# Key weights of the gated heads: eight pitched blocks in DRAM laid out as eight whole pieces

## What was changed

The host no longer transposes: `w_kg` stays (8, 128, 272), so that block k is one piece of 128 x 272 numbers, 139,264 bytes, and its rows of 1088 bytes follow each other without a gap. The kernel's load reads `w_kg[k]` in place of `w_kg[:, k, :]`. Source values, destination, place in the queue and semaphore are the same.

```diff
                         if k == 0:
                             sp.dma_start(wcols[:], io["wcols"]).then_inc(wcols_landed, 16)
-                        sp.dma_start(kgraw[:, k, :], io["w_kg"][:, k, :]).then_inc(kgw_landed[k], 16)
+                        sp.dma_start(kgraw[:, k, :], io["w_kg"][k]).then_inc(kgw_landed[k], 16)
...
     kg = np.concatenate([w_in[:, COL_KG:COL_KG + 256], w_in[:, COL_GK:COL_GK + RANK]], axis=1)
-    w_kg = np.ascontiguousarray(kg.reshape(KT, P, 272).transpose(1, 0, 2))
+    w_kg = np.ascontiguousarray(kg.reshape(KT, P, 272))
```

## What the kernel has to compute

```python
proj = h @ w_in
q_g, k_g, v_g, g_g, gk_lr, q_s, k_s, v_s = jnp.split(proj, split_points(), axis=-1)
...
gk = (jax.nn.log_sigmoid((gk_lr @ w_gk_up + b_gk).astype(jnp.float32)) / GLA_GATE_NORMALIZER)
```

## Baseline

| | us |
|---|---|
| median of 3 runs | 394.38 |
| lowest and highest run | 393.50, 395.52 |
| the profiled execution's own time | 394.25 |
| its span on the slowest core | 392.5 |
| spans of the eight cores | 389.4 to 392.5 |
| TensorE (PE) busy in the span | 382.4 |

### Profiler output for the unedited kernel

How to read it: one execution, slowest core, us unless ns; L and a number is a source line. 1 busy time by engine, 2 the same in 40 slices (tenths; PEclk the granted TensorE clock), 3 DMA queues, 4 the chain that set the end, 5 groups by cost and what they waited for, 6 DMA issues and landing times.

```text
span 392.5 us, 5694 instructions; the slowest of 8 cores (389.4 to 392.5 us)
## 1 busy us (share of the span) xinstructions
PE 382.4 (97%) x2081; PEld 316.7 (81%) x2081; DVE 266.0 (68%) x331; ACT 255.3 (65%) x403; POOL 2.4 (1%) x15
## 2 busy tenths in 40 slices
PE   8999988999999999999999999999999999999996
PEld 7987866888999898787676777888887888888885
DVE  2657036853932256636999964986478999999863
ACT  4467588586822115046787899797588997776761
POOL 2000000000000000000000000000000000000000
PEclk9999999999999999999999999999999999999999
DMA  7995946663833222048953315999999999999901
GB/s 204 293 331 202 277 154 144 231 214 122 256 114 105 103 83 78 2 164 267 301 181 107 109 55 159 298 333 343 329 333 315 337 339 345 311 332 340 326 7 53
DMA packets 24442, 84.39 MB, mean 215 GB/s; under 512 B 2856, under 2 KB 4192, under 8 KB 24288
## 3 DMA queue, kind: packets, MB, share of 16 engines
q1 hardware_dynamic: 24256, 83.51, 64.9%
q10 hardware_dynamic: 160, 0.53, 0.8%
HBM read 83.50 MB, written 0.53 MB: 214 GB/s over the span
## 4 chain that ended last, share of the span: by engine, by line
PE 82%; DMA 6%; SPq 5%; ACT 4%; issue 1%; DVE 1%; ACTq 0%; DVEq 0%
PE ps_all L488 24%; PE ps_all L490 23%; PE ps_all L489 23%; DMA xn<-x_n 6%; PE ps_all L523 4%; PE ps_all L742 2%; PE ps_all L769 2%; SPq L430 2%; SPq L426 1%; ACT whi L938 1%; SPq L405 1%; PE ps_all L871 1%; SPq L414 1%; ACT pre L985 1%; ACT xn L943 1%
## 5 line engine op out<-in xcount | busy, mean ns | idle before, releaser
L1291 DVE TENSOR_TENSOR wlo<-raw,whi 128x1024 fp32r<-128x1024 f32 x128 | 149.9, 1224 | 32.1 <-ACT whi L938 31.9
L938 ACT ACTIVATE whi<-raw 128x1024 fp32r<-128x1024 f32 x124 | 122.3, 1055 | 3.1 <-DMA raw<-weights 3.1
L488 PE MATMUL ps_all<-whi,hTb_hi 128*128 128x512 f32 x104 | 41.0, 394 | 0.0
L490 PE MATMUL ps_all<-wlo,hTb_hi 128*128 128x512 f32 x104 | 40.6, 390 | 0.0
L489 PE MATMUL ps_all<-whi,hTb_lo 128*128 128x512 f32 x104 | 40.5, 389 | 0.0
L488 PE MATMUL ps_all<-whi,xhi 128*128 128x512 f32 (+1 forms) x96 | 37.1, 387 | 2.5 <-DVE wlo L1291 1.8
L489 PE MATMUL ps_all<-whi,xlo 128*128 128x512 f32 (+1 forms) x96 | 36.6, 381 | 0.0
L490 PE MATMUL ps_all<-wlo,xhi 128*128 128x512 f32 (+1 forms) x96 | 36.6, 381 | 0.0
L488 PE MATMUL ps_all<-whi,mhi 128*128 128x512 f32 x64 | 27.2, 425 | 0.0
L488 PE MATMUL ps_all<-xhi,whi 128*128 128x512 f32 x64 | 25.5, 399 | 0.0
L490 PE MATMUL ps_all<-wlo,mhi 128*128 128x512 f32 x64 | 25.1, 392 | 0.0
(11 more groups left out here) (221 smaller groups left out, 738.9 us busy)
## 6 DMA issues: line engine op xcount, KB each, us to landing
raw<-weights SPq DMA_DIRECT2D x128, 512.0 KB, 11.6
xn<-x_n SPq DMA_DIRECT2D x15, 512.0 KB, 5.5
xraw<-x_t SPq DMA_DIRECT2D x7, 512.0 KB, 10.4
kgraw<-w_kg SPq DMA_DIRECT2D x8, 136.0 KB, 10.0
xn<-mem_n SPq DMA_DIRECT2D x2, 512.0 KB, 8.7
mraw<-mem_t SPq DMA_DIRECT2D x1, 1024.0 KB, 5.8
xraw<-x_t SPq DMA_DIRECT2D x2, 256.0 KB, 3.4
rb<-rstd_row ACTq DMA_DIRECT2D x1, 512.0 KB, 6.6
```

The lines of the kernel that those rows point to most:

```text
L488: pe.matmul(dst, s_hi, m_hi, start=first, stop=False, skip_group_check=True)
L490: return pe.matmul(dst, s_hi, m_lo, start=False, stop=last, skip_group_check=True)
L938: act.activation(w_hi_of(p)[:], raw[RAW_SLOT[p][0]][:], ACT.Identity).then_inc(hi_made["act"], 1)
L1291: dve.tensor_tensor(w_lo_of(p)[:], raw[RAW_SLOT[p][0]][:], w_hi_of(p)[:].bitcast(F32), ALU.subtract).then_inc(lo_made["dve"], 1)
```

## Forecast, written ahead of the run

TensorE, busy 97% of the span, bounds the kernel, with an opening paced by transfers. The profiled 394.25 us minus a term of 0 gave about 394.3 us, no effect (0.78); range 392.3 to 396.0 us.

## On the chip

The kernel needs nearly the same time, 0.27% less.

The changed kernel takes 394.06 us in the median of 21 runs; the kernel before, run as often beside it, 395.17 us. The ratio is 0.9973, with a 95% interval from 0.996 to 0.9986: a gain of about 1.1 us, somewhere between 0.6 and 1.6. It is small, and the interval keeps it clear of no effect. The forecast was 394.3 us and no effect; the time lies in the range and within 0.5%, but the term that was set to zero was not zero.

The account below looks back on a forecast made before the run.

Parts of the forecast that it names:

- the term that was set to zero: Opening: DMA time over the key weights' 1.114 MB; change taken as 0, with ends -1.9 and +2.4 us.
- a transfer stage whose time passes to the end: Opening, slowest core: a microsecond of transfer time saved or lost before 34 us moves ScalarE's squares by a microsecond.
- spans follow the start of `gt`: Cores 3 and 0: gate's `gt` starts 3.1 us apart, and their spans differ by 3.1 us as well.
- no later wait of any size takes a gain back: After the opening: TensorE's later waits are too small to undo transfer time saved before 34 us.
- No transfer changes its form: Key-weight loads: 1024 packets of 1088 bytes remain; packets from 512 bytes to 2 KB still 1336.
- The rival of merged packets: Key-weight loads: rows merge into long packets, at most down to 393.4 us; chance 0.05.
- 328 per fully busy engine: Core 0, 14 to 28 us: 312 GB/s at busy share 0.95 means pitched rows are no slower than contiguous ones.
- the 0.9 us of excess: Core 0, 4 to 14 us: 9.6 us of busy time against 8.69 at 328 GB/s; upper bound of the gain there.
- The pitch was the whole excess: Opening transfers: faster rival, saves the 1.92 us ScalarE's first square waited for its tile, giving 392.3 us; chance 0.09.
- Crowding: Transfers ahead of the first `xn` tile: packed rows crowd the memory, up to 2.4 us slower, 396.6 us; chance 0.08.
- the argument that 8704 is harmless because it is none: Key-weight rows: 8704 bytes is neither a power of two nor near the skill page's sizes, so no loss expected.
- The estimate by the page's worst case: Key weights' 3.4 us of transfer: gain of 1.7 us by the skill page's worst pitch, 0.1 us by its mildest.

Follow-up runs that it names:

- the extra load: Changed kernel with one more load of 917,504 bytes behind key-weight block 3, which nothing reads; ratio to the kernel before 1.004, interval 1.0013 to 1.0067.
- the loads-alone kernels: Layer left out, only `x_t` and key-weight blocks loaded in turn, four times over: rows 8704 apart 81.9 and 81.93 us, packed 78.25, rows 9216 apart 78.36.

## Looking back

### Why the prediction was right, and where its working was not

**The opening is a transfer stage whose time passes to the end.** Right in the main: the extra load shows it, and the gain appeared at the first `xn` squares, where it was placed. The finer reading, that spans follow the start of `gt`, held before and is only half of it. In the changed kernel cores 6 and 7 start `gt` at nearly the same time, here ScalarE's rows of core 6 and core 7, each a timeline of its own:

```profile
54.21 1.92 ACT L995 ACTIVATE gt<-pre 128x2048 f32<-128x2048 f32 x1 [0.75 <-ACT rrow L989]
...
54.09 1.92 ACT L995 ACTIVATE gt<-pre 128x2048 f32<-128x2048 f32 x1 [0.72 <-ACT rrow L989]
```

yet their spans are 391.4 and 389.0 us. Core 6 loses most of that later, in TensorE's timeline:

```profile
131.71 0.36 PE L488 MATMUL ps_all<-ktokhi,xthi 128*128 128x256 f32 x1 [1.70 <-issue]
```

a wait of 1.70 us that core 7 does not have. It is the second place that sets cores apart, and the sentence that no later wait of any size takes a gain back was too broad.

**No transfer changes its form.** Right, by equal packet counts. The rival of merged packets is out.

**The one term, taken as 0.** This is the step that failed: "328 per fully busy engine: with pitched rows in flight, no slower than contiguous ones". Dividing the GB/s by the busy share takes the idle share for harmless, and says nothing of how evenly the engines share the work. In the very stretch that was called clean they were far out of step: on core 0 the semaphore of the last key-weight block rose first at 18.1 us and last at 25.1 us. The loss comes due where the queue runs out, from 31 to 34 us, when the fast engines have no work left and the tile still waits for the last one. Read by GB/s alone, 14 to 28 us had (328 - 312)/328 x 14 = 0.7 us of loss on core 0, and the 0.9 us of excess that was held for the upper bound, from 4 to 14 us, did not go away. What the term measured is 1.1 us in the layer, 0.91 and 0.89 us per eight blocks in the loads-alone kernels ((81.9 - 78.25)/4 and (81.93 - 78.36)/4).

**How close the number came is in part luck.** The forecast started from runs with a median of 394.38 us. The 21 runs of the same kernel have 395.17; from there a term of 0, with the same 0.13 us taken off, gives 395.0 us, some 1.0 us above what was measured. The error of the term, 1.1 us, and that of the start, 0.8 us, nearly cancelled.

**The rivals.** "The pitch was the whole excess" named the right cause and about twice the size: 1.1 of its 1.92 us came, and not out of the stretch from 4 to 14 us where it looked for most of it. On the slowest core of the changed kernel TensorE's key products set the pace before all of it could pass. Crowding is refuted on its own ground: packed blocks were never the slower ones, 78.25 against 81.9 us.

**The rule on pitches.** The Trainium skill, page "DMA: Bandwidth & Descriptors", section "Latency and other measured facts", names large powers of two as the bad pitches, with figures from 512 KiB up, and contiguous tiles as a remedy. The remedy worked here. The rule does not cover what was found: 8704 bytes cost 3.65 us where 65,536, a power of two below the page's sizes, cost 1.1, and 512 bytes of padding on 8704 cured it. The measurement decides: for these rows of 1088 bytes beside rows of 4 KB, the worst pitch of those tried was no power of two, and the argument that 8704 is harmless because it is none was wrong. (The estimate by the page's worst case, 1.7 us, should read 1.8; nothing hangs on it.)

Open: why 8704 makes engines lag, which ones they are (no view here names them), and why they lag so much more with `x_t` in company.

### What to carry to other kernels

In a transfer stage with a full queue, compare GB/s with the best stage of the same trace, and do not divide by the busy share before you know how evenly the engines share the work. The spread of one transfer's 16 semaphore steps shows it, and so does a tail in which the share stands near 1/16. Lay out what one transfer reads in one piece, or try a second pitch: the packets stay the same, and it still can save a microsecond. Test a layout in the company it will have, since alone the difference was 0.08 us in place of 0.91.

### What the runs showed of the hardware that was not expected

With key-weight rows 8704 bytes apart, in turn with `x_t`, one DMA engine of 16 was 3.2 us of work behind all others after some 70 us of loads (core 7, 72.48 to 75.72 us); with rows 2176 or 9216 apart, or packed, the same loads took 3.4 to 3.7 us less. Even packed, the engines are not in step: in the layer the first `xn` tile's last step came 2.0 us behind its middle one (3.4 us with the old pitch, means over the cores). Padding rows to multiples of 256 bytes gave nothing over packed rows that start off them (78.40 against 78.25 us, on different chips).
